# RWKV-7 preparation: the decay and a sigmoids grouped, the kk maximum and reciprocal moved ahead of the key products

**Profile.** One profiled execution on the slowest core, in us unless ns is written; L12 is line 12 of the kernel. 1 busy time (PEld: TensorE's weight loads), 2 busy tenths in 40 slices (PEclk: granted clock), 3 DMA queues, 4 the chain that ended last, 5 costly groups with the idle time before them and its releaser, 6 DMA issues.

```text
span 1155.9 us, 18368 instructions
## 1 busy us (share of the span) xinstructions
PE 1095.4 (95%) x7721; PEld 887.9 (77%) x7721; DVE 622.6 (54%) x861; ACT 472.3 (41%) x589; POOL 25.9 (2%) x45
## 2 busy tenths in 40 slices
PE   4999999989999999999998999999999999999997
PEld 2788767777887678778776777888888888878885
DVE  4487874454453347956854539765255333333346
ACT  7332542323232347675545675365212122232333
POOL 0100001000000000011000010000000000000000
PEclk9899999999999999999998999999999999999999
DMA  9867533211012632129521158422444423323211
GB/s 346 280 217 242 169 109 114 75 48 48 12 49 64 237 101 83 56 82 312 172 91 46 65 203 298 156 64 70 130 145 146 146 73 110 108 74 109 73 37 73
DMA packets 106778, 145.44 MB, mean 126 GB/s; under 512 B 3252, under 2 KB 86440, under 8 KB 106696
## 3 DMA queue, kind: packets, MB, share of 16 engines
q1 hardware_dynamic: 93544, 109.25, 28.8%
q0 software_dynamic: 5664, 21.38, 5.4%
q10 hardware_dynamic: 7488, 13.63, 3.2%
HBM read 128.53 MB, written 15.73 MB: 125 GB/s over the span
## 4 chain that ended last, share of the span: by engine, by line
PE 74%; DVE 13%; ACT 7%; issue 3%; DMA 2%; SPq 0%; ACTq 0%; POOL 0%; DVEq 0%
PE bank L2058 73%; DVE wlo L1364 2%; DVE Z L1364 1%; DMA qk<-early_out 1%; DVE q_lev L1364 1%; DMA cond<-in_ada_w 1%; DVE near L1802 1%; ACT whi L874 1%; ACT gate_row L889 1%; ACT LX L1042 1%; DVE SC L1364 0%; DVE mg L1364 0%; ACT L1276 0%; DVE Hb L1772 0%; DVE cum L1545 0%
## 5 line engine op out<-in xcount | busy, mean ns | idle before, releaser
L2058 PE MATMUL bank<-hhi,whi 128*128 128x512 f32 (+1 forms) x816 | 327.2, 401 | 5.8 <-DVE hlo L1364 3.4
L2058 PE MATMUL bank<-hlo,whi 128*128 128x512 f32 (+1 forms) x816 | 318.0, 390 | 0.0
L2058 PE MATMUL bank<-hhi,wlo 128*128 128x512 f32 (+1 forms) x816 | 317.6, 389 | 0.0
L1364 DVE TENSOR_TENSOR wlo<-raw,whi 128x2048 fp32r<-128x2048 f32 (+1 forms) x79 | 168.3, 2130 | 246.3 <-ACT whi L874 245.3
L874 ACT ACTIVATE whi<-raw 128x2048 fp32r<-128x2048 f32 (+1 forms) x79 | 141.1, 1787 | 216.9 <-PE bank L2058 184.7
L2058 PEld LDWEIGHTS bank<-hhi,whi 128*128 128x128 f32 x816 | 155.4, 190 | 46.1 <-issue 5.6
L2058 PEld LDWEIGHTS bank<-hhi,wlo 128*128 128x128 f32 x816 | 155.3, 190 | 32.4
L2058 PEld LDWEIGHTS bank<-hlo,whi 128*128 128x128 f32 x816 | 155.7, 191 | 29.8 <-issue 0.5
L2058 PE MATMUL bank<-whi,d_hi 128*128 128x512 f32 x160 | 63.2, 395 | 1.2 <-DVE hid L1364 1.2
L2058 PE MATMUL bank<-whi,d_lo 128*128 128x512 f32 x160 | 63.1, 395 | 0.0
L2058 PE MATMUL bank<-wlo,d_hi 128*128 128x512 f32 x160 | 63.1, 395 | 0.0
(11 more groups left out here) (351 smaller groups left out, 1581.0 us busy)
## 6 DMA issues: line engine op xcount, KB each, us to landing
raw<-in_w_in SPq DMA_DIRECT2D x33, 1024.0 KB, 5.6
raw<-in_f_in SPq DMA_DIRECT2D x22, 1024.0 KB, 5.1
raw<-in_ada_w SPq DMA_DIRECT2D x16, 1024.0 KB, 5.2
early_out<-gate_row ACTq DMA_DIRECT2D x52, 256.0 KB, 2.1
raw<-in_f_out SPq DMA_DIRECT2D x11, 1024.0 KB, 4.9
cond<-in_ada_w SPq DMA_DIRECT2D x8, 1024.0 KB, 10.9
sg<-early_out POOLq DMA_DIRECT2D x4, 1536.0 KB, 11.4
raw<-in_w_out SPq DMA_DIRECT2D x4, 1024.0 KB, 5.1
```

Of the source, the lines that this page charges most:

```text
L1364: return v.tensor_tensor(out_, a, b, op)
L2058: return t.matmul(out_, lhsT, rhs, start=start, stop=stop, skip_group_check=True)
```

**Timings so far.**

| | before |
|---|---|
| median of 3 runs | 1157.7 us |
| lowest and highest | 1156.52 and 1161.93 us |
| profiled execution, time and span | 1157.7 and 1155.9 us |
| TensorE matmul busy | 1095.4 us (95%) |
| VectorE busy | 622.6 us (54%) |
| ScalarE busy | 472.3 us (41%) |
| mean granted TensorE clock | 0.988 |

**Task.**

```python
r, k, v, w_lo, a_lo, g_lo = jnp.split(u, RW_SPLIT_IDX, axis=-1)
w = -jax.nn.softplus(-(w0 + jnp.tanh(w_lo) @ w2)) - 0.5
decay = jnp.exp(-jnp.exp(w))
a = jax.nn.sigmoid(a0 + a_lo @ a2)
...
kk = heads(k * k_k)
kk = kk * lax.rsqrt(jnp.maximum(jnp.sum(kk * kk, axis=-1, keepdims=True), 1e-24))
k = k * (1.0 + (a - 1.0) * k_a)
...
o = o + jnp.sum(r_h * k_h * r_k, axis=-1, keepdims=True) * v_h
```

**Change tried.** ScalarE now evicts the four "rw w" banks through the decay sigmoid first, and then the four "rw a" banks; before, they alternated. VectorE now takes the maximum of the kk sums right after the scans, then the panel split of "rw kn", then the four key factors, then the reciprocal, and then the K product and the four R*K products. Before, the factors and all these products came ahead of the maximum, and the split came after the reciprocal. No operation is added or removed, and TensorE's program is the same.

```diff
--- before.py
+++ after.py
@@ -995,10 +995,10 @@
                 ps = bank_of("rw w", c)
                 do(decay[:, c, :], ps[:, :], ACT.Sigmoid, bias=vc[:, V_W0 + c:V_W0 + c + 1]).then_inc(free_sem("rw w", c), 1)
                 act.wait_ge(*freed("rw w", c))
+            act.wait_ge(s_rw_k_k, 4)
+            for c in range(4):
                 act.wait_ge(*full("rw a", c))
                 ps = bank_of("rw a", c)
-                if c == 0:
-                    act.wait_ge(s_rw_k_k, 4)
                 do(B[:, c, :], ps[:, :], ACT.Sigmoid, bias=vc[:, V_A0 + c:V_A0 + c + 1]).then_inc(free_sem("rw a", c), 1)
                 act.wait_ge(*freed("rw a", c))
             early("rw kk")
@@ -1545,24 +1545,24 @@
                 v.tensor_tensor_scan(cum[:, c, :], restart[:, :], decay[:, c, :], 0.0, ALU.mult, ALU.add)\
                     .then_inc(s_rw_sums, 1)
                 dve.wait_ge(s_rw_sums, up(s_rw_sums))
+            dve.wait_ge(*full("rw kk"))
+            ts(bonus[:, :], bank_of("rw kk")[0:8, :], 1e-24, ALU.max).then_inc(free_sem("rw kk"), 1)
+            dve.wait_ge(*freed("rw kk"))
+            early("rw kn")
             for c in range(4):
                 dve.wait_ge(*freed("rw a", c))
                 ts(kfac[:, c, :], B[:, c, :], vc[:, V_KA + c:V_KA + c + 1], ALU.mult, col(OM_KA + c), ALU.add)\
                     .then_inc(s_dve_step, 1)
                 dve.wait_ge(s_dve_step, up(s_dve_step))
+            dve.wait_ge(s_rw_norm, 1)
+            v.reciprocal(bonus[:, :], bonus[:, :]).then_inc(s_rw_recip, 1)
+            dve.wait_ge(s_rw_recip, up(s_rw_recip))
             tt(K[:, :, :], K[:, :, :], kfac[:, :, :], ALU.mult).then_inc(s_dve_step, 1)
             dve.wait_ge(s_dve_step, up(s_dve_step))
             for c in range(4):
                 stt(decay[:, c, :], R[:, c, :], vc[:, V_RK + c:V_RK + c + 1], K[:, c, :], ALU.mult, ALU.mult)\
                     .then_inc(s_rw_rkk, 1)
                 dve.wait_ge(s_rw_rkk, up(s_rw_rkk))
-            dve.wait_ge(*full("rw kk"))
-            ts(bonus[:, :], bank_of("rw kk")[0:8, :], 1e-24, ALU.max).then_inc(free_sem("rw kk"), 1)
-            dve.wait_ge(*freed("rw kk"))
-            dve.wait_ge(s_rw_norm, 1)
-            v.reciprocal(bonus[:, :], bonus[:, :]).then_inc(s_rw_recip, 1)
-            dve.wait_ge(s_rw_recip, up(s_rw_recip))
-            early("rw kn")
             for c in range(4):
                 dve.wait_ge(*full("rw kn", c))
                 tt(A[:, c, :], A[:, c, :], bank_of("rw kn", c)[:, :], ALU.mult).then_inc(free_sem("rw kn", c), 1)
```

**Forecast.** The prediction took TensorE (95% busy) to bound the kernel. It added 3.6 us for the late start of "rw kn" and 0.5 us for the clock to 1157.7 us: about 1161.8 us, range 1157.6 to 1167.

**After the run.** Slower: a run takes 0.67% more time than it did.

The changed kernel takes 1167.0 us (median of 11 runs) against 1159.3 us for the kernel before (11 runs). The ratio is 1.0067 with a 95% interval of 1.0053 to 1.0083: it is slower by 7.8 us (6.1 to 9.6). One of the 11 runs of the changed kernel was slow, 1579.4 us at a mean granted clock of 0.655; the ratio leaves it out, and the median of the other ten is 1166.3 us.

A forecast was written before the change was run, and what follows sets the result against it.

The forecast's parts named there:

- Direction: Whole kernel: 1161.8 us forecast against 1157.7 before; chances faster 0.04, within 0.5% 0.73, slower 0.23.
- The bank wait: At the last "rw a" matmul: its bank comes free near 138.2 instead of 135.7, so TensorE resumes about 2.1 us later.
- The scans gain nothing: VectorE's scans: already back to back until 141.9, so no gain; VectorE then idles until the kk sums land, about 148.6.
- The late reciprocal: Ahead of "rw kn": VectorE's reciprocal ends near 162.3, so these matmuls start then instead of at 158.77; 3.6 us lost.
- VectorE's lag absorbed: After the reciprocal: K and R*K products run during TensorE's filler, absorbing some 5 us of lag before prepared keys are needed.
- strongest way to a faster kernel: Later stretches take back the 3.6 us and work slides forward: 1157 us, or 1151 if the clock holds; faster 0.04.
- The clock: Just after the longer gap at "rw kn": the low-clock stretch may be prolonged, for which 0.5 us was added.

**Why the prediction was wrong.**

The main cause: TensorE, which bounds the kernel, got two waits, one for a PSUM bank that ScalarE frees late (at the last of the low-rank matmuls of w and a) and one for a reciprocal that VectorE delivers late (ahead of "rw kn", the matmuls that spread it). Behind each it ran at half its clock, and in the profiled execution that cost more than the waits, some 6.4 us against 3.4. With both orders put back, the early maximum and the late K products kept, the kernel took 0.9978 (0.9956 to 1.0001) of the time before, against 1.0067 (1.0053 to 1.0083) for the whole change.

- **Direction: right, size too small.** The forecast was 1161.8 us, 4.1 us over before, within 1157.6 to 1167. The median was 1167.04 us, just above that range, and by ratio the loss was 7.8 us. The outcome was the one given a chance of 0.23, slower by over 0.5%, and not the one given 0.73.
- **The bank wait: right.** Four decay sigmoids ahead of the first a sigmoid were said to hold the last low-rank matmul about 2.1 us longer. The gap ahead of its weight load grew from 0.24 to 2.38 us. The forecast gave this wait no cost in clock, though, and had the kk sums (the sums of squares) 1.6 us later; in the profiles they were 3.6 us later, counted from the scans. With the sigmoids grouped alone the kernel was 2.1 us slower (0.1 to 3.9).
- **The scans gain nothing: right.** They ran 5.00 us back to back in both orders, and VectorE then stood idle until the kk sums, 8.43 us where the forecast had 6.7.
- **The late reciprocal: right.** Because the panel split waits for ScalarE's half of it (5.14 us) and stands ahead of the factors and the reciprocal, "rw kn" was said to start 3.2 us after TensorE's other work had ended; it waited 2.88 us. By the forecast's own terms that work ends at 158.77 + 1.6 - 0.78 = 159.6 us and not at 159.1, so the wait would be 2.7 us; its loss, 162.3 - 158.77 = 3.5 us (it said 3.6), does not depend on this. In the changed kernel with the split alone moved back the wait vanished and the loss fell from 7.8 to 3.9 us.
- **VectorE's lag absorbed: right.** Counted from the start of the scans, the K product began 20 us later, and the last product that VectorE makes in this stretch ended 7.5 us later (the forecast had a lag of some 5 us). It cost nothing: TensorE's next wait behind this stretch is the same 0.55 us in both kernels, 27.5 us after "rw bonus", the next matmuls on VectorE's results, began. By the same figure the stretches behind gave nothing back either, which was the forecast's strongest way to a faster kernel.
- **The clock: the failed step.** The forecast added 0.5 us for a longer low-clock stretch behind "rw kn", and nothing for the clock behind the bank wait. The windows put some 6.4 us on the clock, of the 9.9 us by which the changed part grew in the profiled executions. Up to the kk sums it grew by 3.6 us, of which 2.1 - 0.5 = 1.6 are waits and 1.9 clock (granted 0.88, before 1.00). From there to "rw kn" it grew by 1.8 us: this stretch takes 14.63 us with no wait in it, so the new wait cost 2.95 us, and a wait for a projection unit's bank that only the kernel before has (0.78 us in its row) had cost 1.12. From there to "rw bonus" it grew by 4.5 us, all clock (granted 0.69, before 0.90). The waits together, 3.4 us net, are close to the 3.6 us forecast. Where the eight passes of "rw kn" ran at 2.4 GHz they took 3.69 us, and 7.19 us at 1.2 GHz.
- **The wait alone does it.** With every order as before and only the reciprocal delayed, TensorE waited 3.81 us at the same place; "rw kn" and what followed ran at a granted clock of 0.74 instead of 0.90, and the kernel was 10.3 us slower (7.2 to 13.3). The Trainium skill, in "TensorE: Matmul & The Clock Gate", Part 1, section "What's actually happening", says that full speed has to be earned: the array's clock depends on how busy TensorE has been of late. These traces agree: in the changed kernel the granted clock was 0.50 for 12.7 us behind the wait ahead of "rw kn", and in the kernel with all orders kept it was 1.00 up to the wait and 0.74 on average behind it.

The clock also fell without any wait ahead of "rw kn": the same stretch ran at 0.90 (kernel before, in two profiled executions), 0.81 (sigmoids grouped alone) and 1.00 (split moved back; split and sigmoids put back). In the kernel before, the dip stood in its rows from 163.2 to 166.6 us as matmuls of 0.63 us instead of 0.39:

```profile
163.20 0.63 PE L2058 MATMUL bank<-hhi,whi 128*128 128x512 f32 x1
```

The forecast knew of the dip but priced its growth as small. What stays open is why these stretches differ among each other, and how the single loss of each run splits between wait and clock, since a trace is one execution and the times are medians of several. The changed part grew by 9.9 us in the trace of the changed kernel (7.8 us by the times), by 4.1 with the sigmoids grouped alone (2.1), by 5.1 with VectorE's new order alone (6.1), by 0.8 with the split moved back (3.9), by 7.2 with the reciprocal delayed (10.3) and by -2.7 with both put back (-2.5). The clock of the parts that the change does not touch moved the spans by several us either way.

One link of the delay is ScalarE's change of table. The load ahead of the square root took 1.28 us, and the root began 1.30 us after the load's start. The Trainium skill, "ScalarE: Activation LUTs", in the section on what ACT_TABLE_LOAD costs, gives about 1283 ns for the load, which agrees, and 2.66 us for a whole switch with its drain; here the switch cost 1.30 us, with ScalarE idle 7.71 us before it, and 1.29 us at the next switch, right behind other work of ScalarE (load at 153.12 us, exponential at 154.41 us). The measurement decides.

**What to carry to other kernels.**

Price a new wait of the bottleneck engine twice when that engine is TensorE: once for the wait, and once for the work behind it at half clock. Here that was 3.4 us of waits and some 6.4 us of clock. A "prefetch" step that waits for another engine (here the low half of a split) should stand behind whatever the bottleneck is about to wait for, not ahead of it. The early maximum may be worth keeping: with the other two moves undone, the kernel took 0.9978 of the time before, though the interval (0.9956 to 1.0001) just reaches no gain at all. When independent evictions share rotating banks, evict in the order in which TensorE wants the banks back.

**What was not expected of the hardware.**

A wait of only 2.9 us was followed by 12.7 us at the low clock (granted clock 0.50), though TensorE was busy all that time: the eight passes of "rw kn" and twelve or so of the projection matmuls, of 0.63 us instead of 0.39, passed before it rose again. And the kernel before lost some time there with no wait at "rw kn" at all: 0.90 over 16.36 us is 3.3 us at half clock, a loss of 1.6 us, alike in two profiled executions.
